# Attention scores formed from high and low parts of keys and queries

## What was changed

Keys and queries are split into a high part (a copy rounded to float32r, by ScalarE) and a low part (the difference, by GpSimd), range by range; each of the three float32 products of a chunk becomes three float32r products. `high(n)` and `low(n)` split the queries of the n-th range in the order and the pair of key blocks that it adds; the first call splits two pairs, the last none. Queries have two buffers.

```diff
@@ GpSimd
+                def low(n):
+                    for m in pairs_of(n):
+                        of = slice(2 * m, 2 * m + 2)
+                        pool.wait_ge(k_hi_ok, m + 1)
+                        pool.tensor_tensor(late.keys_l[:, 0:2, of, :], late.keys[:, 0:2, of, :], late.latent_keys_h[:, :, of, :], ALU.subtract)
+                        pool.tensor_tensor(late.keys_l[:, 2, of, :], late.keys[:, 2, of, :], rope_keys_h[:, of, :], ALU.subtract).then_inc(k_lo_ok, 1)
+                    pool.wait_ge(q_hi_ok, n + 1)
+                    for i in range(3):
+                        last = pool.tensor_tensor(late.q_l[n % 2][:, i, :], queries(n, i), late.q_h[n % 2][:, i, :], ALU.subtract)
+                    last.then_inc(q_lo_ok, 1)
+
                 pool.memset(share[:, :, :], 0.0).then_inc(clear_ok, 1)
+                for n in range(4):
+                    low(n)
                 pool.wait_ge(var_ok, 1)
                 pool.tensor_tensor(root_s[:, :], var_s[:, :], keep.half[:, 0:HEADS], ALU.pow).then_inc(roots_ok, 1)
+                for n in range(4, MINIS):
+                    low(n)
@@ ScalarE
+                def high(n):
+                    for m in pairs_of(n):
+                        of = slice(2 * m, 2 * m + 2)
+                        act.wait_ge(late.pair_in[m], 32)
+                        act.copy(late.latent_keys_h[:, :, of, :], late.keys[:, 0:2, of, :])
+                        act.copy(rope_keys_h[:, of, :], late.keys[:, 2, of, :]).then_inc(k_hi_ok, 1)
+                    if n >= 2:
+                        act.wait_ge(s_ps, BEFORE[n - 1])
+                    for i in range(3):
+                        last = act.copy(late.q_h[n % 2][:, i, :], queries(n, i))
+                    last.then_inc(q_hi_ok, 1)
...
+                high(0)
                 act.wait_ge(state_in, 16)
...
                 last.then_inc(fade_ok, 1)
+                high(1)
                 act.wait_ge(shift_ok, 1)
...
                 exponential(0)
                 copy_probs(0)
+                high(2)
                 for y in FIRST[CHUNKS[0]:]:
                     if last_of(y) is not None:
                         exponential(last_of(y))
...
                             exponential(last_of(y))
+                        if y in BEFORE[2:MINIS - 1]:
+                            high(BEFORE.index(y) + 1)
@@ TensorE, product(y)
-                    if c == CHUNKS[n] - 1:
-                        pe.wait_ge(late.pair_in[m], 32)
-                    if y == 0:
-                        pe.wait_ge(late.pair_in[0], 32)
+                    pe.wait_ge(k_lo_ok, min(2 * c + 2, m + 1))
+                    pe.wait_ge(q_lo_ok, n + 1)
+                    of = slice(c * CHUNK, c * CHUNK + w)
                     for i in range(3):
-                        q = keep.q_lat[:, i, m, :, :] if i < 2 else keep.q_rot[:, m, :, :]
-                        mm = pe.matmul(ps[:, y % SCORE_BANKS, 0:w * P], q.rearrange("p h q -> p (h q)"),
-                                       late.keys[:, i, c * CHUNK:c * CHUNK + w, :].rearrange("p b q -> p (b q)"), start=(i == 0), stop=(i == 2))
+                        high = late.latent_keys_h[:, i, of, :] if i < 2 else rope_keys_h[:, of, :]
+                        mm = split_product(pe, ps[:, y % SCORE_BANKS, 0:w * P], late.q_h[n % 2][:, i, :], late.q_l[n % 2][:, i, :],
+                                           high.rearrange("p b q -> p (b q)"), late.keys_l[:, i, of, :].rearrange("p b q -> p (b q)"),
+                                           i == 0, i == 2)
                     mm.then_inc(s_ps, 1)
```

More of the change, by code:

```diff
@@ L1515, in __init__ @@
     def __init__(self, space, signals):
+        self.latent_keys_h = space.put("keys_h", space.FIRST, [P, 2, BLOCKS, P], F32R)
         high, low = [Parts(space.put(f"late_{j}", space.KV + j * KD * KV_COLS * 4, [P, KD * KV_COLS])) for j in range(2)]
@@ L1527, in __init__ @@
         self.mv = low.take(2, W3)
+        spare = space.KV + KD * KV_COLS * 4 + low.at * 4
+        self.q_h = [space.put(f"q_h{j}", spare + j * 1536, [P, 3, P], F32R) for j in range(2)]
+        self.q_l = [space.put(f"q_l{j}", at, [P, 3, P], F32R) for j, at in enumerate((spare + 3072, space.KV + high.at * 4))]
+        self.keys_l = space.put("keys_l", space.KV, [P, 3, BLOCKS, P], F32R)
         self.gate_in, self.uv_in, self.mask_in, self.mq_in, self.mk_s_in, self.state_in = signals.all("gate_in uv_in mask_in mq_in mk_s_in state_in")
@@ L1563, in attention @@
         lat_o_t = r.sb("lat_o_t", [P, 2, HEADS, OWNED])
+        rope_keys_h = r.sb("rope_keys_h", [P, BLOCKS, P], F32R)
+        (k_hi_ok, k_lo_ok, q_hi_ok, q_lo_ok) = r.all("k_hi_ok k_lo_ok q_hi_ok q_lo_ok")
         (s_ps, ch_ok, top_ok, exp_ok, t_ps, t_ok, pv_ps, inv_ok, lat_o_ok, ot_ps, ot_ok, uv_ps, latent_cat_ok, max_ok) = r.all(
@@ L1626, in last_of, with pairs_of, queries @@
             return n if c == CHUNKS[n] - 1 else None
+        def pairs_of(n):
+            return [0, 1] if n == 0 else [ORDER[n]] if n < MINIS - 1 else []
+        def queries(n, i):
+            q = keep.q_lat[:, i, ORDER[n], :, :] if i < 2 else keep.q_rot[:, ORDER[n], :, :]
+            return q.rearrange("p h q -> p (h q)")
         def streams(of):
```

## What the kernel has to compute

```python
def blk(args):
    ql, qp, i = args
    s = jnp.einsum('bqhc,bkc->bhqk', ql, ckv) + jnp.einsum('bqhr,bkr->bhqk', qp, kpe)
    qpos = i * Q_BLOCK + jnp.arange(Q_BLOCK)
    s = jnp.where(kpos[None, :] <= qpos[:, None], s.astype(jnp.float32) * MLA_SCALE, -jnp.inf)
    p = jax.nn.softmax(s, axis=-1).astype(ckv.dtype)
    return jnp.einsum('bhqk,bkc->bqhc', p, ckv)
```

## Where the time went without the edit

| what | value |
|---|---|
| median of 3 runs | 668.42 us (665.84 to 668.79) |
| profiled execution | 666.67 us |
| span of its slowest core (core 5) | 664.9 us |
| PE busy in 480 to 490 us / granted clock | 2.66 us / 0.60 |
| PE busy in 490 to 500 us / granted clock | 8.54 us / 0.72 |
| PE busy in 500 to 510 us / granted clock | 9.23 us / 1.00 |
| PE busy in each of 510 to 520, 520 to 530, 530 to 540, 540 to 550, 550 to 560 us / granted clock | 10.00 us / 1.00 |
| attention stage, 491.4 to 612 us: first score product starts | 496.45 us |
| ScalarE busy in 491.4 to 594 us | 28.89 us |
| GpSimd busy in 491.4 to 594 us | 1.22 us |

### Its profile

How to read it: one execution, slowest core, us unless ns; L and a number is a source line. 1 busy time by engine, 2 the same in 40 slices (tenths; PEclk the granted TensorE clock), 3 DMA queues, 4 the chain that set the end, 5 groups by cost and what they waited for, 6 DMA issues and landing times. The chain is left out here.

```text
span 664.9 us, 12243 instructions; the slowest of 8 cores (654.3 to 664.9 us)
## 1 busy us (share of the span) xinstructions
PE 615.2 (93%) x4979; PEld 495.2 (74%) x4979; DVE 336.5 (51%) x675; ACT 211.7 (32%) x421; POOL 168.7 (25%) x203
## 2 busy tenths in 40 slices
PE   3999899999998999999999899999859999985994
PEld 3999899588886888878887788787725767765772
DVE  3755559746364446464546274542334222332994
ACT  5336464223321332223312322231212223142442
POOL 1068200142341242343523333421100000000441
PEclk9999999989999999999999899999959999999798
DMA  7989847772254434553543345410289500000921
GB/s 231 285 270 318 248 133 191 258 229 86 80 187 131 124 114 153 171 165 90 178 141 117 104 162 174 137 58 23 66 232 293 180 1 1 0 1 1 285 94 63
DMA packets 40769, 96.02 MB, mean 144 GB/s; under 512 B 6918, under 2 KB 23048, under 8 KB 38154
## 3 DMA queue, kind: packets, MB, share of 16 engines
q1 hardware_dynamic: 37130, 74.27, 36.9%
q0 software_dynamic: 3584, 20.97, 9.5%
HBM read 85.25 MB, written 9.98 MB: 143 GB/s over the span
## 5 line engine op out<-in xcount | busy, mean ns | idle before, releaser
L191 PE MATMUL first_ps<-kv_high,first_xh 128*128 128x512 f32 (+1 forms) x192 | 74.1, 386 | 0.0
L191 PE MATMUL first_ps<-kv_high,kv_xh 128*128 128x512 f32 (+1 forms) x192 | 73.1, 381 | 0.0
L192 PE MATMUL first_ps<-kv_low,first_xh 128*128 128x512 f32 (+1 forms) x192 | 71.6, 373 | 0.0
L193 PE MATMUL first_ps<-kv_high,first_xl 128*128 128x512 f32 (+1 forms) x192 | 71.4, 372 | 0.0
L192 PE MATMUL first_ps<-kv_low,kv_xh 128*128 128x512 f32 (+1 forms) x192 | 70.8, 369 | 0.0
L193 PE MATMUL first_ps<-kv_high,kv_xl 128*128 128x512 f32 (+1 forms) x192 | 70.7, 368 | 0.0
L191 PE MATMUL first_ps<-op_xh,op_wh 128*128 128x258 f32 x184 | 56.1, 305 | 11.0 <-DVE op_wl L403 10.9
L193 PE MATMUL first_ps<-op_xh,op_wl 128*128 128x258 f32 x184 | 52.7, 287 | 0.0
L192 PE MATMUL first_ps<-op_xl,op_wh 128*128 128x258 f32 x184 | 52.7, 286 | 0.0
L403 DVE TENSOR_TENSOR op_wl<-raw,op_wh 128x1024 fp32r<-128x1024 f32 x23 | 28.7, 1246 | 32.3 <-ACT op_wh L330 32.2
L191 PEld LDWEIGHTS first_ps<-op_xh,op_wh 128*128 128x128 f32 x184 | 35.6, 194 | 11.7 <-issue 10.9
(11 more groups left out here) (333 smaller groups left out, 1284.0 us busy)
## 6 DMA issues: line engine op xcount, KB each, us to landing
raw<-w_tiles SPq DMA_DIRECT2D x23, 512.0 KB, 5.6
first_rows<-x_rows SPq DMA_DIRECT2D x16, 512.0 KB
mg_w_rest<-w_out SPq DMA_DIRECT2D x9, 512.0 KB, 11.4
first_xr<-x_t SPq DMA_DIRECT2D x8, 512.0 KB
kv_xr<-x_t SPq DMA_DIRECT2D x8, 512.0 KB, 4.8
late<-s_keys SPq DMA_DIRECT2D x8, 384.0 KB, 7.9
kv_rot<-rot_all SPq DMA_DIRECT2D x16, 144.0 KB, 2.6
mid_w_mem_keys<-w_mem SPq DMA_DIRECT2D x4, 512.0 KB, 6.4
```

The costliest lines, as they stand in the source:

```text
L191: pe.matmul(out, high_w, high_x, start=start, stop=False)
L192: pe.matmul(out, high_w, low_x, start=False, stop=False)
L193: return pe.matmul(out, low_w, high_x, start=False, stop=stop)
```

## Timing with the edit

Run time went down by 0.53%.

| what | before | after |
|---|---|---|
| median | 667.87 us (10 runs) | 663.39 us (10 runs) |
| ratio to before, 95% interval | | 0.9947 (0.9924 to 0.9970) |
| profiled execution | 666.67 us | 663.08 us |
| span of its slowest core (core 5) | 664.9 us | 661.1 us |
| attention stage on core 6, first TensorE instruction to the end of the last | 119.29 us | 114.89 us |

The kernel is 3.5 us faster (interval 2.0 to 5.1 us): the ratio is that of the fast runs' means, and the medians, 4.5 us apart, hold one slow run each. The stage accounts for it: it is 4.4 us shorter on core 6, 4.6 and 5.0 us on cores 4 and 7, and 2.9 us on core 5, which ended last.

A forecast was written before the change was run, and what follows sets the result against it. The prediction took TensorE to bound attention where the change acts: 668.4 us, less 9.2 for shorter score chunks, plus 6.0 for stalls at the start and 1.2 for later ranges, gave 666.4 us, range 661.5 to 671.0 us.

The forecast's parts named there:

- TensorE bounds the stage; 9.2 us saved by shorter score chunks: Attention: 512 wide chunk falls from 2.58 to 2.07 us, 0.51 us on 16 chunks, 0.25 us on 4: 9.2 us saved.
- 6.0 us of stalls at the start, where TensorE waits for the parts: Attention's start: first product near 498.5 instead of 496.45 us, third range's parts late too; 6.0 us lost.
- the 2 us of the first range's delay: Attention's start: the 2 us from the start, added to 510.4 us for the third range, against 507.75 us before.
- 1.2 us later, from ScalarE's added work: Later ranges: ScalarE's additional 1.7 us per range and the shorter product hiding its probability copies may cost 1.2 us.
- The slower side: a low clock at the start, 5 us: First three products take twice their time at low clock: about 5 us more, 671.4 us; slower by over 0.5%: 0.21.
- The likeliest case, within 0.5%: Whole kernel: time within 0.5% of before, chance 0.47; faster by over 0.5% had 0.32.
- the third term: Later ranges in the sum: 1.2 us added for ScalarE's additional work and the shorter product hiding its probability copies.

## Review

### Why the prediction had the direction, and too small a gain

**Main cause.** The kernel got faster by 3.5 us (ratio 0.9947, 0.9924 to 0.9970) because TensorE, busy throughout the middle of the attention stage, spends 2.19 instead of 2.58 us on a 512 wide score chunk, and it got no more because the parts must be made first. On core 6 the account closes: 8.4 us less TensorE time in 20 steps, 3.2 us back at the start of the stage, 1.0 us back in two gaps ahead of the memory attention's transposes where VectorE ends last, which leaves 4.2 us; the stage shows 4.4 us (119.29 to 114.89 us). In the profiled execution the core that ended last gained less, 2.9 us, because its granted clock was at the lower level for a while (0.83 in 520 to 530 us). Each side was moved alone: with the split made but float32 products kept, the stage was 3.2 us longer than before and the kernel 0.7% slower; with one of the three products left out, the step fell by another 0.72 us and the stage by 8.6 us.

**TensorE bounds the stage; 9.2 us saved by shorter score chunks.** The mechanism was right. The size was 8.4 us: nine starts at 0.23 us made 2.07 us, and the chunk takes 2.19 us because the second product starts 0.32 us after the first; a quicker hand-over from the transposes, 0.36 instead of 0.44 us, gives two thirds of that back.

**6.0 us of stalls at the start, where TensorE waits for the parts.** This is the step that failed in size; it was 3.2 us with the float32 products kept. The changed kernel itself agrees: on core 6 its third range began 18.26 us after the stage's start, 16.30 before, although the three chunks ahead of it took 1.1 us less, 3.1 us in all. Two of its terms were too high. The queries' subtractions were priced from a GpSimd product of 128 columns at 0.66 us each; they start 0.41 us after each other, so three take 1.3 and not 2.0 us, and the first score product came at 497.59 us and not 498.5. And the 2 us of the first range's delay were added to the third range's chain, where they never arrived: the first exponential waits for VectorE, which was busy with the sample and began the first chunk's mask at 501.65 us (501.54 before), so the first probability copy started at 504.77 us as before (504.78). Two delays in a row were added where the second began behind another engine's work. These two terms, 0.7 and 2.0 us, are the 2.8 us by which the start was overpriced, but for 0.1 us. The third range's own lateness was seen rightly: it is the split behind the first probability copy that TensorE waits for. With that split made earlier and GpSimd kept off a multiplication of VectorE that its subtractions would have held up, the third range followed the second by 6.8 us instead of 8.7, and the ratio was 0.9896 (0.9877 to 0.9916).

**1.2 us later, from ScalarE's added work.** The size came out about right, 1.0 us, by luck: the mechanism was not this one. TensorE's waits for ScalarE's probability copies stayed 2.8 us in four; what grew was its wait for VectorE's softmax of the memory attention, from 0.7 to 1.6 us. With the split made and float32 products kept, ScalarE had the same added work and that wait was 0.7 us; with one of the three products left out it was 3.0 us. It is the shorter chunk that uncovers VectorE, not ScalarE's work.

**The slower side: a low clock at the start, 5 us.** The slower case had the first three score chunks run at the lower clock level. It came about on one core of eight, and at less than the price. On core 5 the granted clock of 490 to 500 us fell from 0.72 to 0.63, but the first range's products already started 0.23 us apart, from 497.59 us on. On core 0 they started 0.43 us apart: its first chunk took 3.8 instead of 2.26 us and its stage was 1.5 us longer than core 6's. It was not the 5 us, as the clock was full again from the second of the three chunks on. What was not foreseen is a stretch at the lower level later, in 520 to 530 us, with TensorE busy, which cost core 5 another 1.5 us.

**The sum.** 666.4 us was forecast from a median of 668.42 us, 2.0 us less; the measured 663.39 us lies in the range. The terms as measured give 4.2 us less: the start was 2.8 us cheaper than forecast, the third term 0.2 us cheaper, and the saving 0.8 us smaller, so two errors cancelled in part. The likeliest case, within 0.5%, was missed narrowly: the gain is 0.53%, and its interval (0.30% to 0.76%) reaches to both sides of that mark.

### What to carry to other kernels

A change of number format is priced by the distance between starts of the same instruction elsewhere in the same trace; that held here within 6%. When a chain of delays is added up, look at each join for the other engine that the next link also waits for: a delay that ends before that engine is done costs nothing. Work moved to GpSimd is not free of VectorE: before giving it a new place in time, look which VectorE instructions with two SBUF operands run there; one of them took 4.63 us instead of 1.21 here.

### What the runs showed of the hardware that was not expected

VectorE and GpSimd hold each other up for whole instructions. VectorE's multiplication of two SBUF tensors (the sample's 1x1024 probabilities) takes 1.21 us alone; when it met GpSimd's subtractions it took 1.4 to 1.6 us in the changed kernel. When ScalarE made the third range's parts earlier, it took 4.6 us on four cores, and on the other four GpSimd's 512 wide subtraction took 1.86 to 2.28 us instead of 1.28. With GpSimd held back there until the multiplication was over, it took 1.42 to 1.54 us on all eight. VectorE's neighbouring instructions, a sum over one SBUF tensor and a subtraction with one operand in PSUM, ran beside GpSimd's subtractions in the 1.21 us that they took before the change. The Trainium skill, in "SBUF — State Buffer", section "SBUF: two separate sides", calls the port pair that the two share an exclusive lock, which whoever starts first keeps for the whole instruction, and counts VectorE instructions with two SBUF inputs among its users. The trace agrees that one of them stands still, and that the instructions with one SBUF input do not. It adds that VectorE stood through the rest of one GpSimd subtraction and the five that followed it without a gap, 495.42 to 498.65 us, not through one alone; on two other cores it went in after the first, though the next stood as close, and what decides that stays open.

Three GpSimd subtractions of 128 columns in a row start 0.41 us apart, and a product of the same width in an earlier stage had 0.66 us; why they differ was not tried.

A core's granted clock can fall to the lower level for some 3.5 us while TensorE is busy without a gap. In the profiled executions no core of the kernel before shows it between 500 and 540 us, and two cores of the kernel after do (0.83 in a 10 us window). The kernel after has less TensorE work ahead of it (7.76 us busy in 500 to 510 us on core 5, 9.23 before), but so has core 6 (7.75 us), which shows no such stretch. Every other kernel with the split has it too, on one to four cores, with 0.91 granted over 510 to 530 us: also the one that kept the float32 products, on one core, so it does not need shorter score chunks. The cause stays open.
